# Moving the four top-k pieces of each layer to other attention units on VectorE

**Profiler page.** How to read it: one execution, slowest core, us unless ns; L and a number is a source line. 1 busy time by engine, 2 the same in 40 slices (tenths; PEclk the granted TensorE clock), 3 DMA queues, 4 the chain that set the end, 5 groups by cost and what they waited for, 6 DMA issues and landing times.

```text
span 1549.5 us, 16641 instructions
## 1 busy us (share of the span) xinstructions
PE 1420.7 (92%) x6370; PEld 715.7 (46%) x6370; DVE 542.1 (35%) x1012; ACT 422.7 (27%) x821; POOL 11.7 (1%) x22
## 2 busy tenths in 40 slices
PE   7999989899988988998999999898999889899887
PEld 6977775732222222222289777656222222222222
DVE  4746567731111111111257556577111111111112
ACT  4654533221111111111246444332111111111111
POOL 0100000000000000000001000000000000000000
PEclk9999999899999999999999999998999999999999
DMA  7545234799999999999945443547999999999994
GB/s 228 196 166 172 104 107 171 300 386 421 421 420 421 418 421 420 421 422 420 392 136 178 160 156 109 182 178 290 398 420 421 421 420 420 421 420 421 421 421 197
DMA packets 107945, 488.82 MB, mean 315 GB/s; under 512 B 14593, under 2 KB 35153, under 8 KB 58706
## 3 DMA queue, kind: packets, MB, share of 16 engines
q1 hardware_dynamic: 107858, 487.65, 78.8%
HBM read 486.57 MB, written 1.05 MB: 315 GB/s over the span
## 4 chain that ended last, share of the span: by engine, by line
PE 42%; SPq 40%; DVE 6%; DMA 6%; ACT 3%; issue 2%; ACTq 0%; DVEq 0%
SPq L616 26%; SPq L621 13%; PE psA L701 9%; PE psA L1061 8%; PE psG L701 7%; PE psG L910 4%; DMA ew<-in_moe_w_up 4%; PE psT L1094 3%; PE psG L962 3%; DMA ring<-in_w_in 2%; PE psG L1107 2%; DVE a_lo L1487 2%; PE psO L891 1%; PE psT L864 1%; ACT a_hi L1176 1%
## 5 line engine op out<-in xcount | busy, mean ns | idle before, releaser
L1061 PE MATMUL psA<-ew,xe 128*32 128x512 f32 x2048 | 474.7, 622 | 68.1 <-DMA ew<-in_moe_w_up 59.6
L1061 PEld LDWEIGHTS psA<-ew,xe 128*32 128x32 f32 x2048 | 138.6, 114 | 401.2 <-issue 397.2
L1094 PE MATMUL psT<-ew,ptb 128*32 128x512 f32 x1024 | 232.1, 595 | 2.5 <-ACT ptb L1368 2.5
L1925 DVE SCALAR_TENSOR_TENSOR ptb<-ptb,psA 64x256 f32<-64x256 f32 x64 | 26.8, 418 | 484.8 <-ACT ptb L1362 484.8
L1362 ACT ACTIVATE ptb<-psA 64x256 f32<-64x256 f32 x64 | 24.2, 378 | 439.6 <-PE psA L1061 439.6
L1937 DVE COPY ysb<-psT 64x512 f32<-64x512 f32 x64 | 44.0, 688 | 273.6 <-PE psT L1094 273.6
L1487 DVE TENSOR_TENSOR a_lo<-ring,a_hi 128x2048 fp32r<-128x2048 f32 (+2 forms) x56 | 120.1, 2165 | 55.7 <-ACT a_hi L1176 55.3
L1094 PEld LDWEIGHTS psT<-ew,ptb 128*32 128x32 f32 x1024 | 54.0, 109 | 164.5 <-issue 161.2
L1107 PE MATMUL psG<-ysb,share 128*128 128x512 f32 x256 | 125.8, 616 | 2.9 <-DVE ysb L1937 2.9
L1378 ACT ACTIVATE ysb<-psT 64x512 f32<-64x512 f32 x64 | 37.8, 591 | 314.1 <-PE psT L1094 314.1
L1176 ACT ACTIVATE a_hi<-ring 128x2048 fp32r<-128x2048 f32 (+2 forms) x56 | 100.1, 1809 | 27.2 <-DMA ring<-in_w_in 19.2
(11 more groups left out here) (287 smaller groups left out, 1287.7 us busy)
## 6 DMA issues: line engine op xcount, KB each, us to landing
ew<-in_moe_w_gate SPq DMA_DIRECT2D x128, 1024.0 KB, 26.1
ew<-in_moe_w_up SPq DMA_DIRECT2D x128, 1024.0 KB, 26.7
ew<-in_moe_w_down SPq DMA_DIRECT2D x128, 1024.0 KB, 26.7
ring<-in_w_gate SPq DMA_DIRECT2D x32, 1024.0 KB, 5.3
ring<-in_w_in SPq DMA_DIRECT2D x20, 884.0 KB, 4.8
ring<-in_w_branch SPq DMA_DIRECT2D x8, 1024.0 KB, 4.9
ring<-in_w_out SPq DMA_DIRECT2D x8, 1024.0 KB, 10.7
ring<-in_nsa_w_k SPq DMA_DIRECT2D x4, 1024.0 KB, 5.2
```

Source lines behind the costliest of these rows:

```text
L1061: m = pe.matmul(psA[lo:lo + CAP, :], xe[:, h, x, c, :], w[x][:, :, c, :], start=(c == 0), stop=(c == KC - 1))
L1094: m = pe.matmul(psY[lo:lo + CAP, f, :], hidT[:, h, j, CAP * x:CAP * (x + 1)], w[x][:, j, 512 * f:512 * f + 512], start=(j == 0), stop=(j = ...
```

**Old kernel.**

| what | before |
|---|---|
| time, median of 3 | 1551.61 us |
| the profiled execution: time, span | 1551.31 us, 1549.5 us |
| busy: TensorE, VectorE, ScalarE | 1420.7, 542.1, 422.7 us (92%, 35%, 27%) |
| 120 to 240 us: busy TensorE, VectorE, ScalarE | 111.20, 70.62, 57.65 us |
| granted clock of TensorE from 145, 155, 165, 175 us on, 10 us each | 1.00, 0.83, 1.00, 0.83 |
| starts of the first and second MAX8 at 128 keys; at 256 keys | 136.58, 137.30 us; 194.40, 195.39 us |
| starts of the transposes of unit 7, of the last exponential it needs | 193.95 us, 192.54 us (0.29 us long) |
| starts of unit 5's combine, of the pair of subtractions behind it | 185.83 us, 186.75 us (4.49 us long) |
| eight transposes of unit 1 | 1.09 us |

**Computes.**

```python
def dsa_mixer(q, k, v, q_idx, k_idx, w_idx):
    top_k = min(DSA_TOPK_MAX, S // 4)          # 64 of 256
...
        logit = jnp.einsum('bqhd,bsd->bqhs', qi_i, k_idx).astype(jnp.float32) * d_i ** -0.5
        score = jnp.einsum('bqh,bqhs->bqs', w_i, jax.nn.relu(logit))
        score = jnp.where(key_pos[None, None, :] <= t_i[None, :, None], score, NEG_INF)
        _, idx = lax.top_k(score, top_k)
        valid = idx <= t_i[None, :, None]
        k_i = take(k, idx)
        v_i = take(v, idx)
        s = jnp.einsum('bqhd,bqkhd->bhqk', q_i, k_i).astype(jnp.float32) * scale
        p = masked_softmax(s, valid[:, None])
        return jnp.einsum('bhqk,bqkhd->bqhd', p.astype(v_i.dtype), v_i)
...
    for l in range(DEPTH):
        ...
        o_c = dsa_mixer(...)
        merged = jnp.zeros_like(h)
        for i, o in enumerate((o_a, o_b, o_c, o_d)):
            gate = jax.nn.sigmoid((hn @ w_gate[l, i]).astype(jnp.float32)).astype(h.dtype)
            merged = merged + gate * (o.reshape(B, S, MIX_WIDTH) @ w_branch[l, i])
        h = h + merged @ w_out[l]
```

**Change tried.** The table of four places goes. A piece is now placed behind the `combine` of units 1, 3, 5 and 7 in place of 0, 4, 6 and 8; in unit 1 that is ahead of `rest_of_piece`, in the others ahead of `gate_rest`, and in all four a subtraction of line 1487 follows. The pieces and their order are the same.

```diff
-TOPK_AT = {0: (0, 0), 4: (0, 1), 6: (1, 0), 8: (1, 1)}
...
                         TT(gb, gb, gx, ALU.mult).then_inc(S["gelu_b"], 1)
-                    if u in TOPK_AT:
-                        topk(*TOPK_AT[u])
+                    if u in (1, 3, 5, 7):
+                        topk(u // 4, u // 2 % 2)
                     if u in (1, 2):
                         rest_of_piece(2 * (NZ + 4) + u - 1)
                     if u != 2:
```

**Forecast.** TensorE was taken to set the pace, stopping only for late exponentials. Stops of 9.0 us plus 1.5 us of clock made 10.5 us a layer, 21 in two: 1551 + 21 = 1572, rounded down to 1571 us, between 1563 and 1578.

**After the run.** Change in run time: +1.5%.

| | before | after |
|---|---|---|
| time, median (4 runs each, taken together) | 1551.46 us | 1576.35 us (1572.21 to 1577.99) |
| span of the profiled execution | 1549.5 us | 1577.3 us |
| TensorE, VectorE, ScalarE busy | 1420.7, 542.1, 422.7 us | 1431.9, 542.4, 422.0 us |

The ratio is 1.0154, with a 95% interval of 1.0127 to 1.0182: the change made the kernel 24.9 us slower. VectorE and ScalarE are busy for as long as before, so nothing was added; TensorE's busy time grew by 11 us, though it runs the same 6370 matmuls.

A forecast was written before the change was run, and what follows sets the result against it.

The forecast's parts named there:

- What bounds the stage: Attention units: TensorE sets the pace, stopping only where the next unit's exponentials come late, behind VectorE's scores and maxima.
- The old places: Units 0, 4, 6 and 8, where no subtraction follows and TensorE stayed busy: leaving them gives nothing back.
- The four terms: New or longer TensorE stops from the pieces in units 1, 3, 5, 7: 0.7, 3.4, 2.8, 2.1 us; together 9.0.
- The clock: TensorE runs slower for a while after each stop; the new stop should cost 1.5 us a layer.
- The way to the end: Expert weights load only once the attention stage frees their buffers, so 21 us in two layers pass through.
- The way to the other side: Pieces leaving units 4, 6, 8 make the 4.26 and 2.65 us stops disappear: about 1538 us; faster by over 0.3%: 2%.

**Why the prediction was right, and where it was short.**

The main cause, first: each moved piece stands in VectorE's queue between the end of one unit's normalisation, which waits for TensorE, and the scores and maxima of the unit after the next one, for whose exponentials TensorE then waits. TensorE's idle times, called stops here, grew by 19.1 us over both layers, and its matmuls took 6.7 us longer at a lower granted clock. With the same pieces in the same units, but ahead of the normalisation, the kernel took 1547.4 us; behind it, as the change has them, 1576.35 us. The two do the same work, so these 29 us are the price of the place in the queue.

**What bounds the stage.** The prediction said that TensorE sets the pace and stops only where exponentials are late, not where the low parts of the gate weights are. That held. In the changed kernel four of the five stops in a layer end with a result of ScalarE that follows the exponentials, and the fifth, of 0.66 us, with VectorE's scaling of the scores. With the pieces behind the subtractions, so that the low parts are ready early, the kernel took 1580.9 us, slower still.

**The old places.** The prediction said that leaving them gives nothing back, and that was wrong for one of four. With the top-k left out altogether the kernel took 1544.2 us, 7.5 us less than before (3.0 of it in stops). TensorE's long stop, ahead of the transposes of unit 9, fell from 4.26 to 2.66 us, and VectorE's wait for the rounded weights ahead of it from 2.55 to 0.60 us: the piece in unit 6 had held back unit 8's exponentials and with them ScalarE's rounding of the next weights. With one piece alone moved, from unit 6 to unit 5, 1.6 us a layer do come back (4.26 to 2.63 us). The sum suffered little, because the prediction took that same wait of 2.55 us as idle time that the last piece fills, though it goes away when the piece in unit 6 does. The last piece's 4.7 us less the 0.60 us, on a stop of 2.66 us, make 6.8 us, and 6.81 were measured; the prediction's own reading, 4.7 less 2.55 on 4.26, makes 6.4. That the two nearly agree is luck.

**The four terms.** Per layer the prediction had 0.7, 3.4, 2.8 and 2.1 us of new or longer stops, 9.0 in all. The changed kernel's first layer shows 0.66, 3.43 (1.48 to 4.91), 2.93 and 2.55 us (4.26 to 6.81), 9.6 in all with rounding; the second 9.5. The first three came from subtracting the idle time or the slack that was there from the length of the piece, and the trace confirms them to about 0.1 us; the fourth is 0.4 us short, for the reason just given. The piece of unit 3 alone, moved from unit 4, lengthened its stop by 3.45 us and took the kernel from 1552.6 to 1560.8 us.

**The clock.** This is the term that was mis-sized: 1.5 us a layer in the prediction, 3.7 and 3.0 us measured as longer busy time of TensorE for the same matmuls. The prediction read the loss from eight transposes alone (1.97 us against 1.09) and put a rounded sum on one stop. Transposes alone are a poor measure: in the kernel before, those behind the stop of 2.65 us took 1.09 us, and it was the gate matmuls behind them that ran slowly, four of which take 1.07 to 1.09 us further on:

```profile
155.32 1.78 PE L701 MATMUL psA<-a_hi,hn_hi 128*128 128x512 f32 x4
156.90 1.91 PE L701 MATMUL psA<-a_hi,hn_lo 128*128 128x512 f32 x4
...
160.64 1.09 PE L701 MATMUL psA<-a_hi,hn_lo 128*128 128x512 f32 x4
```

What the prediction left out is how long the low clock lasts: behind the new stop of 2.93 us, four transposes and the first 12 gate matmuls ran for 5.95 us at a granted clock of 0.50, which is 1.2 GHz, and the stretch up to the next unit's transposes took 10.97 us against 8.20. That one stretch lost 2.8 us, nearly as much as the stop ahead of it. Another 0.8 us were lost behind the long stop, which had grown from 4.26 to 6.81 us: the stretch from the transposes of unit 9 to those of unit 10 took 11.46 us against 10.63. The Trainium skill, page "TensorE: Matmul & The Clock Gate", section "What's actually happening", says that the slow clock is the default state and that activity lifts it; the rows at 0.50 after the stop and 0.99 later agree.

**The way to the end.** The prediction had the delay pass through in full. The attention stage became longer by 13.3 and 12.5 us, 25.8 in sum, the two profiled spans differ by 27.8 us, and the medians by 24.9. So nothing behind the stage took the delay up: the first load of expert weights was issued at 280.68 us in place of 266.68, late by the 14.0 us by which the first layer's stage ended late, and from the end of the second stage to the end of the kernel both took 547 us. The time came out 5 us above the predicted 1571 us and inside the range: of the 25.8 us that the stage lost, the stops are 19.1, where 18 were forecast, and the clock 6.7, where 3 were.

**The way to the other side.** The strongest rival had the stops of 4.26 and 2.65 us vanish in both layers, for 1538 us. In no kernel run here did they: even with no pieces at all about 2.6 us of each remained. Without the pieces, VectorE's pair of subtractions (4.50 us) and the scores and maxima of unit 9 still stand ahead of the exponentials that the long stop waits for; what else sets the rest was not tested.

**What to carry to other kernels.**

- The cost of an operation in an in-order queue is set by the wait it stands behind. Here the same 15 us of VectorE work a layer, put just ahead of an operation that waits for TensorE, left the kernel at 1547.4 us, 3.2 us above one without that work (its stops only 0.2 us longer over both layers); just behind that operation it took 29 us more. List, for each gap, who waits next on what comes after, and subtract the idle time there: four such subtractions gave the stops of a layer within 0.6 us in sum.
- An idle time that a moved operation would fill may itself be caused by another operation that moves. Count it once: here 2.55 us of it became 0.60 us with the other piece gone.
- A new stop of a TensorE that was busy has a second price, the slow stretch behind it. Read it from a stretch of the same work at both clock levels, in more than one place: behind a new stop of 2.9 us at the same point of the kernel it was 2.77 and 2.72 us in the two layers of the changed kernel, 2.71 and 1.65 us with one piece alone moved there, and 1.76 and 1.72 us with the pieces behind the subtractions.

**What the runs showed of the hardware.**

A stop far shorter than the slow stretch it leaves behind was not expected: 2.93 us of standing still, then 5.95 us at 0.50. Nor is the loss the same after each stop. With the pieces ahead of the normalisation, a stop of 2.65 us was followed by eight transposes that took 1.97 us together, and one of 2.79 us in the same layer by eight that took 1.09 us; the unit behind the latter took 9.33 us (214.55 to 223.88) at a granted clock of 1.00, against 10.63 in the kernel before, behind its stop of 4.26 us. With no pieces at all the granted clock from 155 to 176 us, behind a stop of 2.65 us, was 1.00; with the pieces ahead of the normalisation, behind a stop of the same length, it was 0.91. So the length of a stop alone doesn't tell what the clock will cost, and a few microseconds between two kernels of this kind can be clock that their stops don't explain. What decides it was not tested.
